# Half of the second projection placed inside the first scan: a hybrid layer on Trainium2

**Profile.** How to read it: one execution, slowest core, us unless ns; L and a number is a source line. 1 busy time by engine, 2 the same in 40 slices (tenths; PEclk the granted TensorE clock), 3 DMA queues, 4 the chain that set the end, 5 groups by cost and what they waited for, 6 DMA issues and landing times.

```text
span 1615.7 us, 25691 instructions; the slowest of 8 cores (1605.3 to 1615.7 us)
## 1 busy us (share of the span) xinstructions
PE 1409.0 (87%) x8866; PEld 735.8 (46%) x8866; DVE 661.7 (41%) x1311; ACT 647.3 (40%) x1460; POOL 205.3 (13%) x202
## 2 busy tenths in 40 slices
PE   3689999999977888698888997798668999999997
PEld 3344444444434454444444445445443444444444
DVE  2411112111466564756665328715855221221124
ACT  2811111100666465536776146536737111111035
POOL 1110111110112120211111102004000000000000
PEclk9799999999988999899999999999988999999998
DMA  9939766695476861353333512010404333334503
GB/s 227 150 40 126 104 92 91 82 114 54 46 89 84 126 105 27 51 66 47 47 47 53 73 32 41 2 27 1 54 1 53 50 51 49 43 33 49 54 1 157
DMA packets 186706, 106.61 MB, mean 66 GB/s; under 512 B 77629, under 2 KB 183382, under 8 KB 186582
## 3 DMA queue, kind: packets, MB, share of 16 engines
q0 software_dynamic: 172320, 85.24, 42.3%
q1 hardware_dynamic: 14262, 19.73, 3.8%
HBM read 179.70 MB, written 10.49 MB: 118 GB/s over the span
## 4 chain that ended last, share of the span: by engine, by line
PE 70%; DVE 10%; ACT 7%; issue 7%; DMA 4%; SPq 1%; POOL 1%; DVEq 0%; ACTq 0%; POOLq 0%
PE PS L491 64%; DVE SB L1366 2%; DMA SB<-ffn_w_in 2%; ACT SB L1027 2%; DMA SB<-xin 2%; DVE SB L1377 2%; DVE SB L1405 1%; PE PS L507 1%; PE PS L761 1%; DMA y<-SB 1%; DVE SB L1159 1%; DVE SB L1281 1%; SPq L1640 1%; POOL SB L1567 1%; ACT SB L961 1%
## 5 line engine op out<-in xcount | busy, mean ns | idle before, releaser
L491 PE MATMUL PS<-SB 128*128 128x512 bf16 (+4 forms) x6140 | 1161.9, 348 | 60.1 <-DVE SB L1425 14.5
L491 PEld LDWEIGHTS PS<-SB 128*128 128x128 bf16 x6140 | 540.9, 100 | 654.1 <-issue 102.0
L1172 DVE TENSOR_TENSOR SB<-SB,PS 128x512 bf16<-128x512 f32 x132 | 90.5, 687 | 371.8 <-PE PS L491 363.4
L919 ACT ACTIVATE SB<-PS 128x512 f32<-128x512 f32 x132 | 78.5, 597 | 376.6 <-PE PS L491 376.5
L1165 DVE SCALAR_TENSOR_TENSOR SB<-PS,SB 128x512 f32<-128x512 f32 x96 | 71.7, 751 | 212.8 <-PE PS L491 212.8
L1027 ACT ACTIVATE SB<-PS,SB 128x128 f32<-128x128 f32 x384 | 108.4, 374 | 29.3 <-DVE SB L1405 25.5
L893 ACT ACTIVATE SB<-SB 128x512 bf16<-128x512 f32 x96 | 53.3, 618 | 160.9 <-DVE SB L1165 160.9
L1540 POOL DMA_DIRECT2D SB<-ffn_w_in x44 | 38.7, 885 | 466.5 <-PE PS L491 364.2
L1405 DVE TENSOR_TENSOR SB<-SB 128x512 bf16<-128x512 f32 x96 | 66.8, 706 | 20.8 <-ACT SB L1027 20.0
L1159 DVE TENSOR_TENSOR SB<-SB 128x512 f32<-128x512 f32 x96 | 60.8, 687 | 28.0 <-ACT SB L899 27.7
L1540 POOL DMA_DIRECT2D SB<-w_in x52 | 46.2, 898 | 188.2 <-PE PS L491 188.2
(11 more groups left out here) (149 smaller groups left out, 1148.4 us busy)
## 6 DMA issues: line engine op xcount, KB each, us to landing
SB<-ffn_w_in POOLq DMA_DIRECT2D x44, 512.0 KB, 8.2
SB<-w_mod POOLq DMA_DIRECT2D x18, 1024.0 KB, 13.5
SB<-ffn_w_out POOLq DMA_DIRECT2D x16, 704.0 KB, 8.4
SB<-w_in POOLq DMA_DIRECT2D x16, 512.0 KB, 8.0
SB<-w_in POOLq DMA_DIRECT2D x8, 1024.0 KB, 9.6
SB<-w_out POOLq DMA_DIRECT2D x8, 1024.0 KB, 9.7
SB<-xin SPq DMA_DIRECT2D x12, 512.0 KB, 20.2
SB<-w_in POOLq DMA_DIRECT2D x24, 256.0 KB, 6.5
```

The source lines that it names most:

```text
L491: ins = e.matmul(out, lhsT, rhs, start=(i == 0), stop=(i == last))
L919: e.activation(tmp[n % 3], banks.of("g", i, b, jj, t), AF.Silu).then_inc(*inc("sgt", i, b, jj, t))
L1172: e.tensor_tensor(actT[:, 2 * b + jj, t * 512:(t + 1) * 512], tmp[n % 3], banks.of("u", i, b, jj, t), ALU.mult).then_inc(*inc("actT", i, b ...
```

**Starting point.**

| what | value |
|---|---|
| time, median of 3 runs | 1617.14 us (1615.32 to 1661.63) |
| the profiled execution's own time | 1617.26 us |
| its span, slowest core (all cores) | 1615.7 us (1605.3 to 1615.7) |
| TensorE (PE) busy | 1409.0 us, 87% |
| VectorE (DVE) busy | 661.7 us, 41% |
| ScalarE (ACT) busy | 647.3 us, 40% |
| GpSimd (POOL) busy | 205.3 us, 13% |
| chain that ended last, by engine | PE 70%, DVE 10%, ACT 7%, issue 7%, DMA 4% |

**Reference program.**

```python
xbc = h @ w_in[:, ...]                                  # 1024 -> 1024 (x) + 256 (B) + 256 (C)
xbc = silu(_dwconv_grid(xbc, conv_w, conv_b, rows))     # depthwise 3x3 on a grid, or 3 taps in a row
xs, bm, cm = split(xbc)                                 # 16 heads of 64; B, C: 2 groups of 128 states
y_f, ss_f = _ssd_scan(xs, dt_f, a_f, bm, cm, ssd_h0[:, 0])
y_b, ss_b = _ssd_scan(flip(xs), flip(dt_b), a_b, flip(bm), flip(cm), ssd_h0[:, 1])
y = y_f + flip(y_b) + xs * d_skip
y = _rmsnorm(y * silu(z), ssd_norm_w)

# inside a scan, per chunk of tokens
scores  = einsum('bcthn,bcshn->bctsh', cm, bm) * decay_ts * dt
y_intra = einsum('bctsh,bcshp->bcthp', scores, x)
chunk_state = einsum('bcsh,bcshn,bcshp->bchpn', w_end, bm, x)
h_t = exp(dt_t a) h_(t-1) + dt_t x_t B_t^T ; y_t = h_t C_t
```

**Modification.** Three channel tiles of the second half (j = 0 to 2) are projected in the first half's scan, in the last 12 slots of w = 0 and the last 24 of w = 1: two of a tile's eight matmuls in a slot, into PSUM bank 7, and ScalarE's copy every fourth slot. They go to padded tiles in memory of their own. Bank 7 is no longer used by the scan's small products in those slots. Behind the scan the other three channel tiles are projected, and TensorE waits for the zeroed borders before the convolution.

```diff
@@ -330,6 +330,12 @@
                 assert MA.off <= o_oT
                 MA.off = o_oT
                 self.yz = [c3(512) for _ in range(2)]
+                self.ahead = 3
+                self.pad2 = view(sb, MA.base + MA.off - NCK * 1024, self.ahead * self.PADN, BF16)
+                self.pads = [[self.padv[:, j, :] for j in range(6)] for _ in range(2)]
+                self.pads[1][0:self.ahead] = [self.pad2[:, j * self.PADN:(j + 1) * self.PADN] for j in range(self.ahead)]
+                self.ahead_tiles = [(j, tl) for j in range(self.ahead) for tl in range(self.NTL)]
+                self.ahead_slot = 4 * NCK - 4 * len(self.ahead_tiles)
                 MA.off = o_front
                 self.xcX = MA.take(4 * NT, BF16).rearrange("p (j t) -> p j t", j=4)
                 MM.off = 0
@@ -403,11 +409,11 @@
             def conv_channel(self, g, j):
                 return (g * 4 + j) if j < 4 else (8 + g if j == 4 else 10 + g)
 
-            def pad_at(self, j, tl, dy=0, dx=0):
+            def pad_at(self, g, j, tl, dy=0, dx=0):
                 if self.is2d:
-                    pv = self.padv[:, j, :].rearrange("p (r w) -> p r w", r=18)
+                    pv = self.pads[g][j].rearrange("p (r w) -> p r w", r=18)
                     return pv[:, 8 * tl + 1 + dy:8 * tl + 9 + dy, 1 + dx:65 + dx]
-                pv = self.padv[:, j, :].rearrange("p (s w) -> p s w", s=2)
+                pv = self.pads[g][j].rearrange("p (s w) -> p s w", s=2)
                 return pv[:, :, 1 + dx:257 + dx]
 
             def rows(self, a):
@@ -670,8 +676,8 @@
 
             def ssd_project(M, g, tiles):
                 for j, tl in tiles:
-                    if tl == 0 and j in (0, 4):
-                        e.wait_ge(*slots.landed(("X" if j == 0 else "BC", M.w, g)))
+                    if tl == 0 and j in (0, 3, 4):
+                        e.wait_ge(*slots.landed(("X" if j < 4 else "BC", M.w, g)))
                     bk = begin_front("xc", M.w, g, j, tl)
                     wj = M.ssd_weights(g, j)
                     acc(bk, [(wj[:, k, :], hT[:, k, M.tok(tl)]) for k in range(8)]).then_inc(*inc("f_xc", M.w, g, j, tl))
@@ -689,13 +695,14 @@
                 w, NCK, NTL = M.w, M.NCK, M.NTL
                 if g > 0:
                     ssd_cum(M, g)
-                    ssd_project(M, g, [(j, tl) for j in range(6) for tl in range(NTL)])
+                    ssd_project(M, g, [(j, tl) for j in range(M.ahead, 6) for tl in range(NTL)])
+                    e.wait_ge(*at("pad0", w, g))
                 for j in range(6):
                     e.wait_ge(*at("pad", w, g, j, NTL - 1))
                     e.wait_ge(*at("diag", w, g, j))
                     for tl in range(NTL):
                         bk = begin("cv", w, g, j, tl)
-                        acc(M.rows(bk), [(M.diag[j % 2][:, ti, :], M.pad_at(j, tl, ky - 1, kx - 1))
+                        acc(M.rows(bk), [(M.diag[j % 2][:, ti, :], M.pad_at(g, j, tl, ky - 1, kx - 1))
                                          for ti, (ky, kx) in enumerate(M.taps)]).then_inc(*inc("f_cv", w, g, j, tl))
                 e.wait_ge(*slots.landed(("Z", w, g)))
                 sZ = slots.of(("Z", w, g), 8, 512)
@@ -721,11 +728,23 @@
                         o = slice((c4 * 4 + cc) * 128, (c4 * 4 + cc + 1) * 128)
                         ins = e.matmul(bk[:, cc * 128:(cc + 1) * 128], BT[:, o], CT[:, o], start=True, stop=True)
                     ins.then_inc(*inc("f_cb", w, g, c4))
-                misc = [0]
-
-                def next_misc():
+                misc, ahead = [0], [None]
+
+                def next_misc(ui):
                     misc[0] += 1
-                    return (2, 3, 7)[misc[0] % 3]
+                    return (2, 3)[misc[0] % 2] if g == 0 and ui >= M.ahead_slot else (2, 3, 7)[misc[0] % 3]
+
+                def project_ahead(n):
+
+                    j, tl = M.ahead_tiles[n // 4]
+                    wj = M.ssd_weights(1, j)
+                    if n % 4 == 0:
+                        e.wait_ge(*slots.landed(("X", w, 1)))
+                        ahead[0] = begin("xc", w, 1, j, tl, bank=7)
+                    for k in (n % 4 * 2, n % 4 * 2 + 1):
+                        ins = e.matmul(ahead[0], wj[:, k, :], hT[:, k, M.tok(tl)], start=(k == 0), stop=(k == 7))
+                    if n % 4 == 3:
+                        ins.then_inc(*inc("f_xc", w, 1, j, tl))
 
                 def st_A(u):
                     c, d, half = u
@@ -740,12 +759,12 @@
                                        start=False, stop=(h4 == 3))
                     ins.then_inc(*inc("f_bb", w, g, u))
 
-                def from_states(c):
+                def from_states(ui, c):
                     gc = slice(c * 128, (c + 1) * 128)
                     for d in M.carried(c):
                         kind = ("byf", "byb")[d]
                         e.wait_ge(*at("Sst", w, g, d, c))
-                        e.matmul(begin(kind, w, g, c, bank=next_misc()), CT[:, gc], M.Sstore[d][:, c, :],
+                        e.matmul(begin(kind, w, g, c, bank=next_misc(ui)), CT[:, gc], M.Sstore[d][:, c, :],
                                  start=True, stop=True).then_inc(*inc("f_" + kind, w, g, c))
 
                 def states_across(i):
@@ -756,7 +775,7 @@
                             e.wait_ge(*at("ss_ld%d" % d, w, g))
                         else:
                             continue
-                        bk = begin("str", w, g, d, c, bank=next_misc())
+                        bk = begin("str", w, g, d, c, bank=next_misc(i))
                         for q in range(4):
                             ins = e.transpose(bk[:, q * 128:(q + 1) * 128], M.Ss[si][d][:, q * 128:(q + 1) * 128], identF)
                         ins.then_inc(*inc("f_str", w, g, d, c))
@@ -765,7 +784,7 @@
                     for si, d, c, on in M.steps(i):
                         if on:
                             e.wait_ge(*at("xw", w, g, si, d, i))
-                            bk = begin("rec", w, g, si, d, i, bank=next_misc())
+                            bk = begin("rec", w, g, si, d, i, bank=next_misc(i))
                             for q in range(4):
                                 ins = e.matmul(bk[:, q * 128:(q + 1) * 128], M.T_xw[si][d][:, q * 128:(q + 1) * 128],
                                                M.B_tok[:, c, :], start=True, stop=True)
@@ -780,6 +799,8 @@
                         recur(ui)
                     if ui + 2 < len(M.units):
                         st_A(M.units[ui + 2])
+                    if g == 0 and ui >= M.ahead_slot:
+                        project_ahead(ui - M.ahead_slot)
                     if ui % 4 == 0:
                         yin = begin("yin", w, g, c, bank=4 + c % 3)
                     e.wait_ge(*at("scr", w, g, u))
@@ -797,7 +818,7 @@
                                                M.dskD[:, n, j, :], start=False, stop=False)
                     ins.then_inc(*inc("f_scr", w, g, u))
                     for c_ in M.at_slot(ui, 0):
-                        from_states(c_)
+                        from_states(ui, c_)
 
             def ssd_out(M):
                 w = M.w
@@ -981,7 +1002,7 @@
                     if (j, tl) == (0, 0):
                         e.wait_ge(*at("pad0", M.w, g))
                     e.wait_ge(*at("f_xc", M.w, g, j, tl))
-                    e.copy(M.pad_at(j, tl), M.rows(banks.of("xc", M.w, g, j, tl))).then_inc(*inc("pad", M.w, g, j, tl))
+                    e.copy(M.pad_at(g, j, tl), M.rows(banks.of("xc", M.w, g, j, tl))).then_inc(*inc("pad", M.w, g, j, tl))
 
             def ssd_cum(M, g):
                 n8 = M.NCK * 8
@@ -999,7 +1020,7 @@
                 w, NCK, NTL = M.w, M.NCK, M.NTL
                 if g > 0:
                     ssd_cum(M, g)
-                    ssd_pad(M, g, [(j, tl) for j in range(6) for tl in range(NTL)])
+                    ssd_pad(M, g, [(j, tl) for j in range(M.ahead, 6) for tl in range(NTL)])
                 for j in range(6):
                     ci = M.conv_channel(g, j)
                     for tl in range(NTL):
@@ -1039,6 +1060,11 @@
                         exps(ui, M.units[ui])
                     if ui < M.nstep:
                         store_states(ui)
+                    n = ui - M.ahead_slot
+                    if g == 0 and n > 0 and n % 4 == 0 and n // 4 <= len(M.ahead_tiles):
+                        j, tl = M.ahead_tiles[n // 4 - 1]
+                        e.wait_ge(*at("f_xc", w, 1, j, tl))
+                        e.copy(M.pad_at(1, j, tl), M.rows(banks.of("xc", w, 1, j, tl))).then_inc(*inc("pad", w, 1, j, tl))
                     for c in M.at_slot(ui, 4):
                         e.wait_ge(*at("yz", w, g, c))
                         if c > 0:
@@ -1295,13 +1321,17 @@
                     ins.then_inc(*inc("og", w, h, c2))
 
             def ssd_border(M, g):
-                if M.is2d:
-                    pv = M.padv.rearrange("p j (r w) -> p j r w", r=18)
```

(16 more changed lines are left out.)

**Outcome.** Run time went down by 1.2%.

The change takes the kernel from 1617.89 to 1598.38 us (medians of 20 runs each); the ratio of the times is 0.9879, with a 95% interval of 0.987 to 0.9888. That is 19.6 us less (1617.9 x 0.0121), where 12 were forecast, and the time lies under the range of 1600 to 1613 us.

The account below looks back on a forecast made before the run. VectorE and ScalarE were taken to pace the scan, TensorE alone the projection behind it. 1617.1 us less 15.6 us of removed matmuls plus 3.5 us put into the scans gave 1605.0 us, range 1600 to 1613.

Parts of the forecast that it names:

- The side: Whole kernel: faster, 1605 us forecast; chance 0.01 of faster by over 2%, 0.98 within 2%, 0.01 slower by over 2%.
- stood alone on the chain behind each scan: Second half's projection: TensorE alone, on the chain of waits, 13.01 us for 48 matmuls and 22.91 us for 108.
- 15.6 were forecast: Behind both scans: projection matmuls taken off the chain, 5.2 us in the small part and 10.4 us in the large.
- No new wait of note opened ahead of the convolution: Ahead of the convolution: VectorE's first tap matrices are ready before the shortened projection ends, near 624 us; no new wait.
- the slow start: Small part's projection: first 24 matmuls took 7.82 us at a lower clock; expected to stay, with 5.2 us removed.
- 48 matmuls at 0.216 us: Large part's projection: 48 matmuls leave the chain at 0.216 us each, 10.4 us.
- 3.5 us for the work put into the scans: First half's scans: cost allowed for two matmuls a slot, 0.43 us, and a 0.59 us ScalarE copy every fourth slot.
- 2 and 1.5 us were allowed: Scan cost by part: 2 us in the small part, 1.5 us for the large part's six rounds.
- 3.3 us of idle TensorE against 3.9 us of new work: Small part's scan: TensorE's idle time in 13 us, nine slots, against the added work; 2 us allowed.

**Why the prediction was wrong.**

The side was right, the size was not: 12.1 us were forecast, 19.6 us came, and 1598.4 us lie under the range of 1600 to 1613 us.

What was right. The matmuls of the second half's projection stood alone on the chain behind each scan, and half of them could be taken off it. **That is the main cause of the 19.6 us:** judged by the kernel before with the two side effects built in (the same matmuls in the scan but thrown away, and free banks behind it), moving them is worth 5.0 us in the small part and 9.6 us in the large one, 14.6 us where 15.6 were forecast. No new wait of note opened ahead of the convolution: in the small part it now waits 0.27 us for a tap matrix.

The step that failed: "I expect the slow start to stay and 5.2 us to go", and the same for the large part, where only 48 matmuls at 0.216 us were counted. The time came out below the range because nothing was put down for the clock and the waits behind the scans, which gave 8.6 us. The slow start did not stay. Before, TensorE ran at a granted clock of 0.54 and 0.52 for the 7 us behind the two scans, that is mostly at 1.2 GHz of its 1.2 and 2.4 GHz levels, and the first 24 matmuls of the small part took 7.82 instead of 5.19 us. After, the clock is 1.0 in both windows. The Trainium skill, "TensorE: Matmul & The Clock Gate", section "Part 1: The HAM clock gate", says that the gate has just these two levels and sets them by how busy TensorE has lately been; the trace agrees: before the fall in the large part TensorE was busy 27.2 us of the scan's last 42, in the changed kernel 34.9.

**The main cause of the extra gain is a pair: the scan now feeds TensorE up to its end, and TensorE no longer idles some 2 us for a bank between the scan and the projection.** Put into the old kernel without moving any work, the pair brings 8.1 us (ratio 0.995, 0.9932 to 0.9967), and shortens the stretch from the scan's last decay product to the convolution's first activation by 3.4 us in the small part and 5.2 in the large one. Each alone does less in the large part: the discarded matmuls nothing (0.4 us longer; a wait of 2.17 us for a bank was still there and the clock fell in all cores, in half of them for a shorter while), the free banks 3.9 us (the clock fell for a shorter while). With two channel tiles moved instead of three, the clock held at 1.0 behind the large part's scan where its last slots were fed, in spite of waits of 1.64 us, and fell to 0.53 where its last eight were empty, with waits of 1.55 us. For the small part the pair isn't shown apart: no kernel had a fed scan and the old wait of 0.62 us there. That the low clock itself costs time shows in the kernel before: with the same wait of 0.62 us, that stretch in the small part took 17.78 us in a core at 0.54 and 16.00 us in one at 0.80. With the full change, but the large part's old bank assignment, 5.2 us of that stretch and 4.7 us of the kernel are lost again, with the clock down to 0.62; about 2.7 us of the 5.2 are the waits themselves. The wait for the bank was in the trace: 1.98 us ahead of the projection and 0.82 us ahead of the convolution. I read the length of the projection there and not the idle time in front of it. That the change would lift it could be worked out as well: PSUM banks go round by one counter, and three fewer tiles in the small part turn the large part's first sum from bank 5, still being read, to bank 7. This part of the gain is luck of the counter and not a merit of the idea.

The second step that failed, less weighty: 3.5 us for the work put into the scans. They cost 0.3 us net, from first to last decay product: 28.72 to 29.15 us in the small part and 68.80 to 68.64 in the large one. Over the slots with new work alone it is 0.8 us (15.77 to 16.20 and 42.37 to 42.71), where 2 and 1.5 us were allowed; the rest is a large part's scan that was 0.5 us faster in the slots ahead of them. In the small part 3.3 us of idle TensorE against 3.9 us of new work looked too tight. TensorE's 11.85 us busy of 16 became 14.74, and the pace was still set by VectorE and ScalarE. The Trainium skill, "Perfetto Trace Analysis", section "Identifying the Most-Contended Engine", warns that the busy share of matmuls is a poor measure of what TensorE has left, as they are pipelined, and sends the reader to the rate of useful arithmetic and the busy share of the weight loads. The trace agrees: there was room although matmuls were shown busy for 74% of the window, and the weight loads were busy 8.63 us of the 16 before, and 10.18 after. The discarded matmuls alone didn't lengthen that scan's last 12 slots at all (15.76 against 15.77 us); the change did, to 16.20 us, so the 0.4 us belong to the copies and the wait for them. The copies sit where ScalarE waited: before, 1.32 us in each round of four slots in the large part, after, 0.64 us (slowest core of the kernel after, ScalarE; start us, us, instruction, [idle before <- ended by]):

```profile
1005.41 0.59 ACT L1067 CAST SB<-PS 128x512 bf16<-128x512 f32 x1 [0.32 <-PE PS L745]
...
1008.70 1.14 ACT L1048 ACTIVATE SB<-PS,SB 128x128 f32<-128x128 f32 x4 [0.64 <-DVE SB L1435]
```

The sum, put right: 14.6 for the moved matmuls, 8.6 for clock and waits, less 0.3 for the scans, is 22.9 us. The eight cores' median span fell by 21.0 us (1609.8 to 1588.8), the time by 19.6. The difference of about 2 us lies in stretches that the change doesn't touch. The longest is from the large part's last attention head to its first convolution, 63.26 to 64.73 us (medians), and that is the clock again: in the last head's state updates TensorE is thin, busy 2.81 us of 7 in core 0 of the kernel after, and the low clock behind them lasted longer in seven of the eight cores. Core 0, before and after:

```profile
865.00:875.00 10.00, 7.84 (x35) 3.69 (x37) 5.96 (x15) 7.62 (x18) 0.00 (x0) 0.83 1.09 161
```

```profile
856.00:866.00 10.00, 8.49 (x31) 3.78 (x32) 5.49 (x14) 6.30 (x14) 0.00 (x0) 0.66 1.15 182
```

The eighth core of the kernel after (core 4) has 0.83 there too, and 63.48 us. Why the low stretch grew in a stage whose work is the same was not tried. A start-up that was 2.0 us shorter works against it, for no reason that the runs show.

**What to carry to other kernels.**

Where matmuls are moved into a stretch in which TensorE is half idle, count twice: what leaves the chain, and what the clock gives back behind that stretch. Look at the granted clock in the microseconds right behind it, and at the idle time in front of the first matmul there: waits of 2.17 and 0.82 us for banks cost 5.2 us here, as the clock fell with them. Whenever a change alters how many buffers are drawn from a shared counter, list the bank of every tile before and after, for a later stage can gain or lose by it without having been touched.

**What was not expected of the hardware.**

- Two causes of a low clock whose effects don't add up. In the large part (granted clock in the 7 us behind the scan; a scan is fed where it has the two extra matmuls a slot up to its end, else thin): thin scan and a wait of 1.98 us 0.52; fed scan and a wait of 2.17 us 0.78 and 0.62 in the slowest cores of two kernels, where in both some cores had about 0.76 and the others about 0.60; thin scan and no wait 0.76; fed scan and no wait 1.0. With two waits of 0.71 and 0.93 us behind a fed scan (two channel tiles moved instead of three) it was 1.0 as well.
- The small part kept its clock at 1.0 when its last four scan slots were left without projection matmuls, where the large part, with eight left, did not (0.53).
- TensorE took two 512-column matmuls more in each of the last 12 slots of the small part's scan, where it was already shown busy 74% of the time (11.85 of 16 us), and without the copies the slots got no longer (15.76 against 15.77 us).
- The same kernel in the same execution had a low clock for twice as long in some cores as in others, behind the same scan: 17.78 and 16.00 us for one stretch.
